# Reordering the first block's mixer: decay softplus beside the forget gates, weight splits moved ahead of other work, rotary between two softmaxes

## The chip, the cores and the metric

The program runs on one core of one Trainium2 chip. The time is the device time of one launch in microseconds (us). A smaller time is better.

## The reference, cut to what matters

The network is two layers of a "first block" and then two layers of a second one, on 256 tokens of width 1024 in float32. The change lies in the mixer of the first block, which runs twice (layer 0 and layer 1). For each layer:

```python
lx, ly, fq, fk, fv, ff, rq, rk, rv, rg = split(rms_norm(x) @ w_in)
# 1. RG-LRU: conv, two gates, a decay, a scan
xc  = causal_conv(lx)
r, i = sigmoid(xc @ w_r + b_r), sigmoid(xc @ w_i + b_i)
a   = exp(-8 * r * softplus(-lam));  u = sqrt(1 - a*a) * (i * xc)
lru = scan(h = a*h + u) * gelu(ly)
# 2. forgetting attention, 8 heads of 64
c   = cumsum(log_sigmoid(ff + b_f))
fox = softmax(fq @ fk.T / 8 + c_q - c_k, causal) @ fv
# 3. retention, 4 heads, on rotary(rq), rotary(rk), rv, gated by silu(rg)
mix = concat(lru, fox, ret) @ w_out
# then cross attention over mem: mem @ w_ck, mem @ w_cv, ...
```

The softplus of the vector `lam` (256 values) depends on a parameter alone. The products `mem @ w_ck` and `mem @ w_cv` do not depend on the mixer, and the kernel runs them in between its steps.

## The kernel before

Every weight matrix is streamed from HBM in one fixed order as "slots" of 1024 x 256 numbers, each slot in two halves of 512 KB. A half passes four stations. SyncE's queue copies it to one of four `raw` buffers. ScalarE writes its rounded high part `w_hi` (`split_hi`, L837). VectorE writes the rest `w_lo` (`split_lo`, L1331). TensorE then multiplies it in three products (high by high, low by high, high by low, L286). One half of a slot is 24 matmuls. All buffers form a ring of four halves: `raw` is loaded again when the `w_lo` of the half four places back is made, and `w_hi` and `w_lo` are written again when TensorE has finished the half four places back.

Each engine has its own program, in order, and the engines meet by semaphores only. In the scalar and the vector program `ahead(name)` makes the split of the slot *after* `name`, so where this call stands decides when the next slot is ready, and what stands behind it on the same engine. In the mixer the slots come as ..., `fv0`, `fv1`, `rv`, `ck0` to `ck3`, `cv0` to `cv3`, `wo0`, ...; the eight `ck`/`cv` slots are the "memory slots".

TensorE's order around the change, in either kernel: `f`, `fv0`, `fv1`, 8 small products for the cumulative sum (L415), `rv`, the LRU's gate products (L432), `ck0`, `ck1`, `ck2`, two products that rotate `rq` and `rk` (L439), and then a pipelined loop over the heads of the forgetting attention. Turn n of that loop makes the scores of head n (L451), turns the probabilities of head n-1 (L363), and multiplies those of head n-2 with the values (L358, L359); `ck3` stands in turn 1 and `cv0` in turn 4. After the loop comes retention, with `cv1`, `cv2` and `cv3` in between.

ScalarE before: `out_rows` of `rv` (L952), four sigmoids (L981), split of `ck1`, then softplus of `lam` as Abs (L984), Exp (L986) and Ln (L988), wait for VectorE's `lam_scaled`, Exp and Tanh of the decay (L991, L992), `read_memory_slot(0)` (L970) and split of `ck2`, Sqrt (L996), Gelu (L997), wait for `lru_made`, `y_hi` (L999), read of slot 1 and split of `ck3`. In the loop: exponentials of head n (L1008, L1009), copy of the turned probabilities (`fox_copy`, L1016), read of slot 2 and split of `cv0` in turn 1, read of slot 3 and split of `cv1` in turn 4.

VectorE before: split of `ck0`, convolution (L1523, L1528), split of `ck1`, the end of the softplus (L1533 to L1539), split of `ck2`, LRU (L1542 to L1554), low half of its output, split of `ck3`, rotary of q and k (L1565 to L1568, each three operations), then the softmax of each head (L1580 to L1586, L1446), with the split of `cv0` after head 1 and that of `cv1` after head 4.

`misc[0]` is the PSUM bank into which both the rotated q and the attention's first output go, so the values of head 0 may be written only after the rotary has read it.

Of the kernel before, what the change touches and what calls it, by code (L numbers as in the profile page):

```python
# [99 lines left out]
def build(nc, A):  # L100
# [181 lines left out]
    def tensor_program():  # L282
# [107 lines left out]
        for L in range(DEPTH):  # L390
# [63 lines left out]
            def fox_turn(h):  # L454
                T.wait_ge(*probs_made.at(head + h + 1))
                causal_turn(bank[4 + h % 2], logit[h % 2][:, 0, :]).then_inc(*turned.next())
# [9 lines left out]
            for n in range(8 + 2):  # L466
                if n < 8:
                    fox_scores(n)
                if n in (1, 4):
                    memory_slot(3 + n // 4)  # L470
                if 1 <= n < 9:
                    fox_turn(n - 1)
                if n >= 2:
                    fox_values(n - 2)


            T.wait_ge(*rot_made.at(2 * L + 2))
            for h in range(4):
# [350 lines left out]
    def scalar_program():  # L829
# [106 lines left out]
        for L in range(DEPTH):  # L936
# [19 lines left out]

            AC.wait_ge(*f_read.at(L + 1))
            AC.activation(f8[:, 1, :], f8[:, 0, :], ACT.Abs, bias=small[0:8, SM1["fox_b"]]).then_inc(*f_abs.next())
            AC.wait_ge(*f_abs.last())
            AC.activation(f8[:, 1, :], f8[:, 1, :], ACT.Exp, scale=-1.0).then_inc(*f_exp.next())  # L960
            AC.wait_ge(*f_exp.last())
            AC.activation(f8[:, 1, :], f8[:, 1, :], ACT.Ln, bias=one[0:8]).then_inc(*f_ln.next())
            ahead(at("fv1"))
            out_rows(11, "fv1")
# [18 lines left out]
            memory_slot(0)  # L983
            AC.activation(stat[:, 0, 0:2], small_1("lam"), ACT.Abs).then_inc(*own.next())  # L984
            AC.wait_ge(*own.last())
            AC.activation(stat[:, 0, 0:2], stat[:, 0, 0:2], ACT.Exp, scale=-1.0).then_inc(*own.next())  # L986
            AC.wait_ge(*own.last())
            AC.activation(stat[:, 0, 0:2], stat[:, 0, 0:2], ACT.Ln, bias=one).then_inc(*lam_ln.next())  # L988
            AC.wait_ge(*lam_scaled.at(L + 1))
# [6 lines left out]
            AC.activation(lru_u, lru_u, ACT.Sqrt)  # L996
            AC.activation(lru_g, proj[:, 8, :, :], ACT.Gelu_apprx_tanh).then_inc(*gelu_made.next())  # L997
            AC.wait_ge(*lru_made.at(L + 1))
            AC.activation(y_hi[:, 0:2, :], lru_h, ACT.Copy).then_inc(*lru_hi.next())  # L999
            memory_slot(2)  # L1000

# [16 lines left out]
            for n in range(8 + 2):  # L1018
                if n < 8:
                    exps(n, logit[n % 2][:, 0, 0:S], logit[n % 2][:, 0, S:S + P])  # L1020
                if n in (1, 4):
                    memory_slot(3 + n // 4)
                if 1 <= n < 9:
                    fox_copy(n - 1)
                if n >= 2 and n % 2:
                    h = n - 2
                    AC.wait_ge(*values_made.at(head + h + 1))
                    AC.activation(y_hi[:, 2 + h // 2, :], misc[(h // 2) % 2][:, 0, :], ACT.Copy).then_inc(*y_hi_made.next())
# [290 lines left out]
    def vector_program():  # L1319
# [149 lines left out]
        for L in range(DEPTH):  # L1469
# [45 lines left out]


            lx = proj[:, 7, :, :]
            V.wait_ge(*proj_out.at(9 * L + 8))
# [12 lines left out]
            ahead(at("ck0"))  # L1531
            st = lambda n: stat[:, n, 0:2]
            V.tensor_scalar(st(1), small_1("lam"), -1.0, 0.0, ALU.mult, ALU.max).then_inc(*own.next())  # L1533
            V.wait_ge(*own.last())
            V.wait_ge(*lam_ln.at(L + 1))
            V.tensor_tensor(st(1), st(1), st(0), ALU.add).then_inc(*own.next())
            V.wait_ge(*own.last())
            V.tensor_scalar(st(2), st(1), -8.0, None, ALU.mult)
            V.tensor_scalar(st(3), st(1), 8.0, None, ALU.mult).then_inc(*lam_scaled.next())  # L1539
            ahead(at("ck1"))  # L1540
            V.wait_ge(*decay_made.at(L + 1))
            V.tensor_tensor(lru_u, lru_a, lru_a, ALU.mult).then_inc(*own.next())  # L1542
            V.wait_ge(*own.last())
            V.scalar_tensor_tensor(lru_u, lru_u, 1.0, lru_t, ALU.add, ALU.mult).then_inc(*root_in.next())
            V.tensor_tensor(lru_i, lru_i, xc, ALU.mult).then_inc(*own.next())
            V.wait_ge(*own.last())
# [7 lines left out]
            V.tensor_tensor(lru_h, lru_h, lru_g, ALU.mult).then_inc(*lru_made.next())  # L1554
            V.wait_ge(*lru_made.last())
            low_half(y_lo[:, 0:2, :], lru_h, y_hi[:, 0:2, :], lru_hi.at(L + 1), own)
            ahead(at("ck2"))


            for n in range(2):  # L1560
                dst, other = (lru_a, lru_t)[n], (lru_u, lru_h)[n]
# [28 lines left out]
            for n in range(8 + 2):  # L1590
                if n < 8:
                    fox_softmax(n)
                if n in (1, 4):
                    ahead(at("ck3" if n == 1 else "cv0"))
                if n >= 2 and n % 2:
                    h = (n - 2) // 2
                    low_half(y_lo[:, 2 + h, :], misc[h % 2][:, 0, :], y_hi[:, 2 + h, :], y_hi_made.at(8 * L + h + 1), y_made)
# [615 lines left out]
```

## Time and profile before

| | us |
|---|---|
| time, median of 3 runs | 2316.05 |
| lowest and highest | 2312.98, 2322.48 |
| the profiled execution's own time | 2330.04 |
| its span | 2328.6 |
| mean granted TensorE clock | 0.976 |

TensorE is busy for 94% of the span, VectorE for 61%, ScalarE for 48%. The span is what the profiler's records cover; the execution's own time is 1.4 us longer. The stages around the change lie at about 87 to 160 us (layer 0) and 583 to 657 us (layer 1). Times of a row count from the start of the span.

### The profile page before, as it was taken

To read this page: it belongs to the slowest core of one execution; us is meant where nothing else is said; L and a number is where in the kernel's file an instruction comes from. 1 tells how busy PE (TensorE), PEld (TensorE's weight loads), DVE (VectorE), ACT (ScalarE), POOL (GpSimd) and SP (SyncE) were. 2 spreads that over 40 slices of the span, in tenths; PEclk is the share of its full clock that TensorE was granted. 3 is DMA by queue.
4 is the path that set the end of the run, shared out by engine and by line. 5 is a ranking of instruction groups with operands and counts; after the bars stand their busy time and mean duration, and the time that the engine had idled before them with its cause. 6 is when DMAs were issued, how large, how long until landed. Compare 5 with 4: busy or idle time off the path is not lost.

```text
span 2328.6 us, 41302 instructions
## 1 busy us (share of the span) xinstructions
PE 2194.7 (94%) x17598; PEld 2099.7 (90%) x17598; DVE 1427.4 (61%) x2184; ACT 1118.1 (48%) x1726; POOL 91.0 (4%) x95
## 2 busy tenths in 40 slices
PE   6889899999889899999998999999999999999999
PEld 6868789999768799989997888999999988888999
DVE  5654666556547566566568567656566575667664
ACT  4554444434645454444445555544444445455443
POOL 4100000000000000000000000000000000000000
PEclk9989999999989999999999999999999998999999
DMA  5423246645324255645655223555556543234664
GB/s 211 156 78 127 88 142 202 213 145 184 107 73 146 95 177 193 205 159 183 200 179 163 84 90 125 180 189 186 180 188 199 167 160 109 93 121 149 194 191 160
DMA packets 98488, 360.37 MB, mean 155 GB/s; under 512 B 11136, under 2 KB 11149, under 8 KB 97920
## 3 DMA queue, kind: packets, MB, share of 16 engines
q1 hardware_dynamic: 96192, 349.22, 46.2%
q0 software_dynamic: 1680, 5.35, 0.7%
q8 instruction: 139, 2.28, 0.4%
q10 hardware_dynamic: 432, 3.15, 0.3%
q14 instruction: 45, 0.37, 0.0%
HBM read 356.61 MB, written 3.43 MB: 155 GB/s over the span
## 4 chain that ended last, share of the span: by engine, by line
PE 78%; DVE 14%; ACT 6%; issue 2%; DMA 0%; POOL 0%; ACTq 0%; DVEq 0%; SPq 0%; POOLq 0%
PE bank L286 69%; DVE w_lo L1331 3%; ACT w_hi L837 2%; PE bank L358 2%; DVE x L1393 1%; DVE xn_lo L1353 1%; DVE sq L1389 1%; PE bank L696 1%; PE bank L363 1%; DVE sq L1911 1%; PE bank L359 1%; DVE rinv L1711 1%; PE bank L354 0%; DMA raw<-in_stream 0%; DVE rinv L1383 0%
## 5 line engine op out<-in xcount | busy, mean ns | idle before, releaser
L1331 DVE TENSOR_TENSOR w_lo<-raw,w_hi 128x1024 fp32r<-128x1024 f32 x664 | 797.5, 1236 | 419.7 <-ACT w_hi L837 419.0
L286 PE MATMUL bank<-xn_hi,w_hi 128*128 128x256 f32 x3168 | 898.5, 284 | 50.2 <-DVE xn_lo L1353 43.2
L286 PE MATMUL bank<-xn_lo,w_hi 128*128 128x256 f32 x3168 | 888.1, 280 | 0.0
L286 PE MATMUL bank<-xn_hi,w_lo 128*128 128x256 f32 x3168 | 887.9, 280 | 0.0
L837 ACT ACTIVATE w_hi<-raw 128x1024 fp32r<-128x1024 f32 x664 | 672.1, 1049 | 245.4 <-PE bank L286 232.8
L286 PEld LDWEIGHTS bank<-xn_hi,w_hi 128*128 128x128 f32 x3168 | 602.8, 190 | 60.5 <-issue 46.8
L286 PEld LDWEIGHTS bank<-xn_lo,w_hi 128*128 128x128 f32 x3168 | 601.5, 190 | 1.6 <-issue 1.4
L286 PEld LDWEIGHTS bank<-xn_hi,w_lo 128*128 128x128 f32 x3168 | 601.1, 190 | 0.0
L286 PE MATMUL bank<-hid_hi,w_lo 128*128 128x256 f32 x1056 | 295.0, 279 | 0.0
L286 PE MATMUL bank<-hid_hi,w_hi 128*128 128x256 f32 x1056 | 295.0, 279 | 0.0
L286 PE MATMUL bank<-hid_lo,w_hi 128*128 128x256 f32 x1056 | 295.0, 279 | 0.0
L286 PEld LDWEIGHTS bank<-hid_hi,w_hi 128*128 128x128 f32 x1056 | 199.7, 189 | 0.0
L286 PEld LDWEIGHTS bank<-hid_hi,w_lo 128*128 128x128 f32 x1056 | 199.0, 188 | 0.0
L286 PEld LDWEIGHTS bank<-hid_lo,w_hi 128*128 128x128 f32 x1056 | 199.0, 188 | 0.0
L893 ACT ACTIVATE hid_hi<-act_t 128x512 fp32r<-128x512 f32 x66 | 41.7, 632 | 195.3 <-DVE act_t L1407 195.3
L889 ACT ACTIVATE act_t<-act_t 128x512 f32<-128x512 f32 x66 | 41.8, 633 | 187.3 <-DVE act_t L1402 187.3
L286 PE MATMUL bank<-y_hi,w_hi 128*128 128x256 f32 x384 | 108.8, 283 | 10.4 <-DVE w_lo L1331 5.2
L286 PE MATMUL bank<-y_lo,w_hi 128*128 128x256 f32 x384 | 107.8, 281 | 0.0
L286 PE MATMUL bank<-y_hi,w_lo 128*128 128x256 f32 x384 | 107.8, 281 | 0.0
L1955 POOL TENSOR_TENSOR sq<-sq 128x512 f32<-128x512 f32 x39 | 54.4, 1395 | 1329.0 <-ACT sq L848 1328.1
L286 PEld LDWEIGHTS bank<-y_hi,w_hi 128*128 128x128 f32 x384 | 73.4, 191 | 12.9 <-issue 8.1
L1407 DVE TENSOR_TENSOR act_t<-act_t,bank 128x512 f32<-128x512 f32 x66 | 45.4, 687 | 52.9 <-PE bank L286 52.9
(351 smaller groups left out, 2820.2 us busy)
## 6 DMA issues: line engine op xcount, KB each, us to landing
raw<-in_stream SPq DMA_DIRECT2D x664, 512.0 KB, 4.2
skew<-vec POOLq DMA_DIRECT2D x12, 192.0 KB, 4.0
table<-skew POOLq DMA_DIRECT2D x1, 1408.0 KB, 7.3
con<-in_con ACTq DMA_DIRECT2D x1, 1029.0 KB, 14.9
x<-in_x ACTq DMA_DIRECT2D x1, 1024.0 KB, 6.8
xn<-in_mem ACTq DMA_DIRECT2D x1, 1024.0 KB, 11.6
out<-x SPq DMA_DIRECT2D x4, 256.0 KB, 3.4
logit<-in_small POOLq DMA_DIRECT2D x3, 288.5 KB, 2.9
```

Of the source, the lines that this page charges most:

```text
L286: m = T.matmul(out, a, b, start=first and j == 0, stop=True, skip_group_check=True)
L358: T.matmul(out, v_of(0), pT[:, 0:S], start=first, stop=False, skip_group_check=True)
L359: return T.matmul(out[:, P:S], v_of(1), pT[:, S:S + P], start=False, stop=last, skip_group_check=True)
L363: m = T.transpose(dst[:, to * P:(to + 1) * P], src[:, frm:frm + P], c("ident"))
L696: T.matmul(out[:, LATE], q[:, P:S], k, start=True, stop=True)
L837: AC.activation(w_hi[m % RING], raw[m % RING], ACT.Copy).then_inc(*hi_done.next())
L889: AC.activation(act_t, act_t, ACT.Silu).then_inc(*silu_made.next())
L893: AC.activation(hid_hi[:, 2 * j:2 * j + 2, :], act_t, ACT.Copy).then_inc(*hid_hi_made.next())
L1331: V.tensor_tensor(w_lo[m % RING], raw[m % RING], w_hi[m % RING].bitcast(F32), ALU.subtract).then_inc(*lo_done.next())
L1353: m = V.scalar_tensor_tensor(xn_lo[:, k, :], x[:, k, :], gain[:, k:k + 1], xn_hi[:, k, :].bitcast(F32), ALU.mult, ALU.subtract)
L1407: V.tensor_tensor(act_t, act_t, dense[1], ALU.mult).then_inc(*up_read.next())
L1955: G.tensor_tensor(sq[:, 0:2, :], sq[:, 0:2, :], sq[:, pair_of(b), :], ALU.add).then_inc(*summed.next())
```

## The change

The arithmetic stays the same; only the order on three engines changes, and it does so in both layers.

ScalarE: the softplus of `lam` moves up and is interleaved with the forget gates' own Abs, Exp and Ln (L958 to L962). The read of slot 1 and the split of `ck3` move ahead of the wait for `lru_made`; the read of slot 2 and the split of `cv0` follow that wait directly, ahead of the loop. The read of slot 3 and the split of `cv1` move from turn 4 to turn 2, between the exponentials of head 2 and the copy of head 1.

VectorE: the end of the softplus moves ahead of the convolution. The split of `ck2` moves behind the first two operations of the LRU, the split of `ck3` ahead of the low half, and the split of `cv0` ahead of the loop. The rotary of q follows the softmax of head 0, that of k the softmax of head 1, and the split of `cv1` the softmax of head 2.

TensorE: its wait for the rotary moves from the start of retention to turn 2 of the loop, ahead of the values of head 0.

```diff
 tensor
+                if n == 2:
+                    T.wait_ge(*rot_made.at(2 * L + 2))
                 if n >= 2:
                     fox_values(n - 2)
-            T.wait_ge(*rot_made.at(2 * L + 2))
 scalar
             AC.activation(f8[:, 1, :], f8[:, 0, :], ACT.Abs, bias=small[0:8, SM1["fox_b"]]).then_inc(*f_abs.next())
+            AC.activation(stat[:, 0, 0:2], small_1("lam"), ACT.Abs).then_inc(*own.next())
...
             AC.activation(f8[:, 1, :], f8[:, 1, :], ACT.Exp, scale=-1.0).then_inc(*f_exp.next())
+            AC.wait_ge(*own.last())
+            AC.activation(stat[:, 0, 0:2], stat[:, 0, 0:2], ACT.Exp, scale=-1.0).then_inc(*own.next())
...
             AC.activation(f8[:, 1, :], f8[:, 1, :], ACT.Ln, bias=one[0:8]).then_inc(*f_ln.next())
+            AC.wait_ge(*own.last())
+            AC.activation(stat[:, 0, 0:2], stat[:, 0, 0:2], ACT.Ln, bias=one).then_inc(*lam_ln.next())
             ahead(at("fv1"))
...
             memory_slot(0)
-            (the same three activations of lam)
             AC.wait_ge(*lam_scaled.at(L + 1))
...
             AC.activation(lru_g, proj[:, 8, :, :], ACT.Gelu_apprx_tanh).then_inc(*gelu_made.next())
+            memory_slot(2)
             AC.wait_ge(*lru_made.at(L + 1))
             AC.activation(y_hi[:, 0:2, :], lru_h, ACT.Copy).then_inc(*lru_hi.next())
-            memory_slot(2)
+            memory_slot(3)
...
                     exps(n, logit[n % 2][:, 0, 0:S], logit[n % 2][:, 0, S:S + P])
-                if n in (1, 4):
-                    memory_slot(3 + n // 4)
+                if n == 2:
+                    memory_slot(4)
                 if 1 <= n < 9:
                     fox_copy(n - 1)
 vector
             ahead(at("rv"))
+            (wait for lam_ln; the four small operations of the softplus)
             (convolution)
             ahead(at("ck0"))
-            (the four small operations of the softplus, with the wait for lam_ln)
-            ahead(at("ck1"))
             V.wait_ge(*decay_made.at(L + 1))
             V.tensor_tensor(lru_u, lru_a, lru_a, ALU.mult).then_inc(*own.next())
             V.wait_ge(*own.last())
             V.scalar_tensor_tensor(lru_u, lru_u, 1.0, lru_t, ALU.add, ALU.mult).then_inc(*root_in.next())
+            ahead(at("ck1"))
...
             V.wait_ge(*lru_made.last())
+            ahead(at("ck2"))
             low_half(y_lo[:, 0:2, :], lru_h, y_hi[:, 0:2, :], lru_hi.at(L + 1), own)
-            ahead(at("ck2"))
-            for n in range(2):
+            ahead(at("ck3"))
+            def rotary(n):
...
                 if n < 8:
                     fox_softmax(n)
-                if n in (1, 4):
-                    ahead(at("ck3" if n == 1 else "cv0"))
+                if n < 2:
+                    rotary(n)
+                if n == 2:
+                    ahead(at("cv0"))
```

## Rows read from the trace of the kernel before

**Rows 1.** The page: its span, TensorE's share, the chain that ended last.
```profile
span 2328.6 us, 41302 instructions
...
PE 2194.7 (94%) x17598; PEld 2099.7 (90%) x17598; DVE 1427.4 (61%) x2184; ACT 1118.1 (48%) x1726; POOL 91.0 (4%) x95
...
PE 78%; DVE 14%; ACT 6%; issue 2%; DMA 0%; POOL 0%; ACTq 0%; DVEq 0%; SPq 0%; POOLq 0%
```
**Rows 2.** Timeline of TensorE, layer 0: start, duration, operation, idle before and its releaser.
```profile
106.51 1.99 PE L432 MATMUL bank<-lru,small 128*128 128x256 f32 x8
...
121.17 0.36 PE L286 MATMUL bank<-mem_hi,w_hi 128*128 128x256 f32 x1 [1.76 <-DVE w_lo L1331]
...
132.41 0.35 PE L286 MATMUL bank<-mem_hi,w_hi 128*128 128x256 f32 x1 [2.96 <-DVE w_lo L1331]
...
148.88 0.69 PE L358 MATMUL bank<-probT,proj 128*64 128x256 f32 x1
...
151.93 0.58 PE L286 MATMUL bank<-w_hi,mem_hi 128*128 128x256 f32 x1
```
**Rows 3.** Timeline of TensorE, layer 1.
```profile
589.66 1.99 PE L415 MATMUL bank<-act_t,rows 8*128 8x256 f32 x8 [0.97 <-DVE act_t L1508]
...
649.08 0.58 PE L286 MATMUL bank<-w_hi,mem_hi 128*128 128x256 f32 x1
```
**Rows 4.** Timeline of ScalarE, layer 0.
```profile
108.64 1.57 ACT L981 ACTIVATE lru<-bank,small 128x256 f32<-128x256 f32 x4
...
111.98 0.21 ACT L984 ACTIVATE stat<-small 128x2 f32<-128x2 f32 x1
112.21 1.28 ACT L986 ACT_TABLE_LOAD   x1
...
115.33 1.28 ACT L991 ACT_TABLE_LOAD   x1
...
118.24 0.58 ACT L970 ACTIVATE proj<-bank 128x512 f32<-128x512 f32 x1
...
120.73 1.28 ACT L996 ACT_TABLE_LOAD   x1
...
125.45 0.63 ACT L997 ACTIVATE lru<-proj 128x512 f32<-128x512 f32 x1
...
140.62 0.51 ACT L1008 ACTIVATE logit<-logit,stat 128x256 f32<-128x256 f32 x1 [1.57 <-DVE stat L1584]
...
141.51 0.57 ACT L970 ACTIVATE probT<-bank 128x512 f32<-128x512 f32 x1
...
143.88 0.47 ACT L1016 ACTIVATE probT<-bank 128x384 f32<-128x384 f32 x1
```
**Rows 5.** Timeline of VectorE, layer 0.
```profile
104.93 1.52 DVE L1528 SCALAR_TENSOR_TENSOR lru<-proj,small,lru 128x255 f32<-128x255 f32 x3
...
115.69 0.17 DVE L1539 TENSOR_SCALAR stat<-stat 128x2 f32<-128x2 f32 x1
...
126.19 0.69 DVE L1548 TENSOR_TENSOR lru<-lru,lru 128x512 f32<-128x512 f32 x1 [2.10 <-ACT lru L997]
...
128.22 0.69 DVE L1554 TENSOR_TENSOR lru<-lru,lru 128x512 f32<-128x512 f32 x1
...
131.04 2.36 DVE L1331 TENSOR_TENSOR w_lo<-raw,w_hi 128x1024 fp32r<-128x1024 f32 x2 [0.67 <-ACT w_hi L837]
133.32 0.69 DVE L1565 TENSOR_TENSOR lru<-proj,cos 128x512 f32<-128x512 f32 x1
...
135.25 0.69 DVE L1565 TENSOR_TENSOR lru<-proj,cos 128x512 f32<-128x512 f32 x1
...
137.18 0.42 DVE L1580 CUSTOM_DVE_ANT_0 logit<-bank,xn 128x256 f32<-128x256 f32 x1
...
139.74 0.42 DVE L1580 CUSTOM_DVE_ANT_0 logit<-bank,xn 128x256 f32<-128x256 f32 x1
```
**Rows 6.** Stretches of layer 0: length, busy time by engine, granted clock, DMA share, GB/s.
```profile
144.00:156.00 12.00, 11.07 (x38) 8.41 (x39) 6.89 (x28) 6.54 (x19) 0.00 (x0) 0.50 0.27 87
156.00:174.00 18.00, 15.46 (x86) 11.56 (x85) 7.21 (x29) 6.85 (x23) 0.00 (x0) 0.89 0.20 60
```

More of the change, by code:

```diff
@@ L983, in scalar_program @@
             memory_slot(0)
-            AC.activation(stat[:, 0, 0:2], small_1("lam"), ACT.Abs).then_inc(*own.next())
             AC.wait_ge(*own.last())
-            AC.activation(stat[:, 0, 0:2], stat[:, 0, 0:2], ACT.Exp, scale=-1.0).then_inc(*own.next())
-            AC.wait_ge(*own.last())
-            AC.activation(stat[:, 0, 0:2], stat[:, 0, 0:2], ACT.Ln, bias=one).then_inc(*lam_ln.next())
             AC.wait_ge(*lam_scaled.at(L + 1))
@@ L1514, in vector_program @@
             ahead(at("rv"))
+            st = lambda n: stat[:, n, 0:2]
+            V.wait_ge(*lam_ln.at(L + 1))
+            V.tensor_scalar(st(1), small_1("lam"), -1.0, 0.0, ALU.mult, ALU.max).then_inc(*own.next())
+            V.wait_ge(*own.last())
+            V.tensor_tensor(st(1), st(1), st(0), ALU.add).then_inc(*own.next())
+            V.wait_ge(*own.last())
+            V.tensor_scalar(st(2), st(1), -8.0, None, ALU.mult)
+            V.tensor_scalar(st(3), st(1), 8.0, None, ALU.mult).then_inc(*lam_scaled.next())
             lx = proj[:, 7, :, :]
@@ L1531, in vector_program @@
             ahead(at("ck0"))
[L1532 to L1539, printed above, removed]
-            ahead(at("ck1"))
             V.wait_ge(*decay_made.at(L + 1))
```

## The prediction

> **What bounds the kernel now.** I read the page first. TensorE is busy for 94% of the span and carries 78% of the chain that ended last [rows 1], so a change in order can win only where TensorE stands still, or where it runs sparse work while other engines set the pace. Then the timeline of TensorE through layer 0's mixer [rows 2]. It shows two full stops for a weight split: 1.76 us ahead of `ck2` (121.17) and 2.96 us ahead of `ck3` (132.41). After `ck3` comes a stretch of small products for the attention heads, until `cv0` starts at 151.93. The chain of work in that stretch alternates between VectorE's softmax and ScalarE's exponentials. So the quantity to work out is the start of `cv0`. Layer 1 repeats the pattern, with `cv0` at 649.08 [rows 3]. After `cv0` the two kernels issue the same work in the same order, so what is won up to there is kept.
>
> Third, the timelines of ScalarE and VectorE [rows 4, 5]. From the sigmoids at 108.64 to `cv0` they are the chain: the split of `ck2` on ScalarE is behind the softplus of `lam` and the decay, the split of `ck3` behind `y_hi`, and the eight heads behind both splits and the rotary. I take the sigmoids as the starting mark: before, mark to `cv0` is 151.93 - 108.64 = 43.29 us.
>
> **What is removed on ScalarE.** Abs, load, Exp, load, Ln of `lam` fill 111.98 to 115.33, 3.35 us, two table loads of 1.28 us among them [rows 4]. Beside the forget gates the lam operations share those loads. The load at L991 stays, as sigmoid and exponential already need separate loads here. The decay therefore runs 3.35 us sooner after the mark.
>
> The Trainium skill ("ScalarE: Activation LUTs", What ACT_TABLE_LOAD costs) prices every switch of table at a load of about 1.28 us plus a drain of about 1.38 us. By this the removed piece would be worth some 2.8 us more per layer, an estimate from that page. The trace does not agree: from 112.21 to 115.33 the rows leave 3.12 us for two loads and two activations, no more than the 2.56 us of the loads and the activations themselves [rows 4]. The measurement decides.
>
> **What it adds.** (a) VectorE does four small operations, 0.17 us each [rows 5], before the convolution instead of in an idle spot. Serially 0.68 us; with the usual overlap I take 0.56. In layer 0 the convolution ends at 106.45 (104.93 + 1.52) and TensorE's gate products begin at 106.51 [rows 2, 5], so nothing hides this: +0.56 us. What waits for it is the gate products, the sigmoids and everything behind them. (b) Three small activations enter the forget-gate chain on ScalarE. Abs and Exp of `lam`, 0.2 us each, stand ahead of the gates' Ln. In layer 0 there is still work of `fv1` on TensorE to cover them; in layer 1 TensorE already waits 0.97 us for `c_ready` (589.66) [rows 3], so they add 0.4 us there. The 0.56 us of (a) I take as covered in layer 1, because `rv` ends later than the convolution once the sums are late. Bounds for (a) and (b) together per layer: 0 if an idle spot covers them, 1.1 if neither is covered. I take 0.56 and 0.40.
>
> **The new chain, mark to `cv0`, leg by leg** [rows 4, 5]:
> - Sigmoids and split of `ck1`: 111.98 - 108.64 = 3.34.
> - Table load and Exp/Tanh of the decay: 118.24 - 115.33 = 2.91.
> - Read of slot 0, split of `ck2`: 120.73 - 118.24 = 2.49.
> - Sqrt and Gelu, each with its load: 2 x (1.28 + 0.63), with hand-overs 3.87. `root_in` is there by then, since VectorE makes it during the split of `ck2`. The 1.5 us stop of before at the Sqrt goes.
> - VectorE from Gelu to `lru_made`: 0.11 + 128.22 + 0.69 - 126.19 = 2.83, and 0.06 hand-over.
> - Split of `ck3`: 133.32 - 131.04 = 2.28. ScalarE's half of it is done in the meantime, as it has been moved ahead of the wait.
> - Low half: 0.69 less 0.08 overlap, 0.60. Split of `cv0`: 2.28. ScalarE's half follows `y_hi` and the read of slot 2, and ends before VectorE needs it.
> - Softmax 0: 139.74 - 137.18 = 2.56. Rotary q: 135.25 - 133.32 = 1.93. Softmax 1: 2.56. Rotary k: 1.93. Moving the rotary therefore saves nothing: the 3.86 us stand on the same engine in the same chain, only later. Its gain would be in filling VectorE's idle time during the exponentials, but `fox_softmax` waits for them inside, so the rotary stands behind that wait.
> - Softmax 2 up to its exponentials: 140.62 - 139.74 = 0.88; these, 141.51 - 140.62 = 0.89.
> - Read of slot 3 and split of `cv1`, now ahead of `fox_copy(1)`: 143.88 - 141.51 = 2.37. Behind this on ScalarE stands the copy, 0.47 and 0.05 hand-over, and TensorE's values of head 1 wait for the copy. This is the new wait.
> - Values of head 1 and scores of head 4: 151.93 - 148.88 = 3.05 [rows 2], at the low clock as before [rows 6].
>
> Sum: 3.34 + 2.91 + 2.49 + 3.87 + 2.83 + 0.06 + 2.28 + 0.60 + 2.28 + 2.56 + 1.93 + 2.56 + 1.93 + 0.88 + 0.89 + 2.37 + 0.52 + 3.05 = 37.35 us, against 43.29. That is 5.94 less; after the additions 5.38 in layer 0 and 5.54 in layer 1.
>
> On TensorE this reads so [rows 2]. `ck1` ends at 121.17 - 1.76 = 119.41 now, so with the 0.56 `ck2` could start at about 119.9. Its splits end on ScalarE at 109.20 + 8.74 = 117.9, the first half 1 us sooner, and VectorE adds 1.2 to it: 118.1, in time. The slots `ck0` and `ck1` take 5.6 us each (108.2 to 119.4), so `ck2` ends at 125.5. The rotation and two heads' scores take 2.6 (from 126.8 to 132.41 - 2.96 = 129.45), and end at 128.1. `lru_made` is at 109.20 + 8.74 + 3.87 + 2.89 = 124.7, so the first half of `ck3` is ready at 125.9 and the second at 127.0, and `ck3` follows at once. That is 4.3 us before the 132.41 of now. The small products then wait more, and `cv0` starts at about 146.5 instead of 151.93. Values 0 now wait for the rotary of k, made at 124.7 + 2.28 + 0.60 + 2.28 + 2.56 + 1.93 + 2.56 + 1.93 = 138.9; values 1 can run from 143.5 only, so this new wait has some 4.5 us of room and isn't last. Transfers hide: the raw halves of `cv1` can be issued at about 129, when the low parts of `cv0` are made, and are split at 141. The split of `cv1` no longer stands between softmax 4 and 5, but it was under `cv0` there. Nothing is won or lost by that.
>
> So: -5.38 - 5.54 = -10.9 us. The profiled execution has a span of 2328.6 and its own time of 2330.0; it would become 2319. It is 14 us above the median of the runs, and I carry the difference over: 2316.05 - 10.9 = 2305.1.
>
> **Unknown: the clock.** From 144 to 156 TensorE was granted 0.50, that is 1.2 of 2.4 GHz, after a stretch of small products with short stops; it rose to full speed during `cv0` [rows 6]. The new order has the same kind of stretch ahead of `cv0`, only earlier. I take the same cost. Bounds: if the rise comes at once with `cv0`, the 4.1 us from 151.93 to 156 shrink by half, -2 per layer; if it comes as much later, +2. With the additions' bounds this is -16 to -6 in all; as the two layers draw separately, the forecast's own range is -8 to -14, 2302 to 2308.
>
> **Rivals.**
> 1. *The waits come back in the new places.* ScalarE's read of slot 2 needs the end of `ck2`, at 125.5, while ScalarE is free for it at 125.3. There is no room here: each us by which `ck2` is late moves all behind it, the split of `cv0`, both softmaxes, the split of `cv1` in front of `fox_copy(1)`. With `ck2` late by 2 to 3 us, as it is now (it starts 1.3 us later today), the gain is about 2.7 per layer: 2311. For it: the chain has two more hand-overs between engines than before. Against: `ck2`'s low half has 1.6 us of room.
> 2. *The clock stays up.* With both full stops gone TensorE has no long pause before `cv0`. At 2.4 GHz the 3.05 us of values and scores shrink by half, 1.5, and `cv0` gains 2.0: 3.5 per layer, -17.9 in all: 2298. Against: the rows show 0.50 from 144 on, after stops that were shorter than either of the two removed; those before it in the new order are as long.
> 3. *The low clock lasts: slower than before.* The sparse stretch from `ck3` to `cv0` stays about as long as it was. If the clock should not rise in `cv0` but stay at 1.2 GHz through the 18 us that are at 0.89 now, their 15.5 us of TensorE work [rows 6] grow by up to 12 us a layer: 2305 + 24 = 2329. It decides from 5.5 us a layer. Against: `cv0` is dense work and lifted the clock in the trace.
> 4. *No effect within the run*: the order is different but what bounded it, two softmaxes' hand-overs, is the same: 2316. It needs ScalarE's 3.35 us to be worth nothing, while the stops ahead of `ck2` and `ck3` name the splits behind it.
>
> **Chances.** Forecast 0.72, rival 1 0.14, rival 2 0.07, rival 3 0.04, rival 4 0.03. 0.5% is 11.6 us, about what a measurement of this kernel can tell from no change, so faster by more begins at 2304.5. That lies 0.6 us below my forecast: of its 0.72 I count 0.33 as faster and 0.39 as same. Faster 0.33 + 0.07 = 0.40; same 0.39 + 0.14 + 0.03 = 0.56; slower 0.04. The range leaves out 3, 4 and most of 2, and reaches to rival 1: 2299 to 2312.
>
> **What would show it.** Right: ScalarE's 3.35 us between the split of `ck1` and the decay gone, with two table loads fewer a layer; no stop at `ck2` and `ck3`; `cv0` at 146.5 and near 638; values 1 released by ScalarE's copy at 143.5; the gate products of layer 0 begun 0.56 us later; the wait for `c_ready` in layer 1 grown to 1.4 us. Wrong: a stop ahead of `ck3` released by VectorE; `cv0` later than 149; a granted clock that differs from 0.50 ahead of `cv0`; a stretch after `cv0` that is longer than the 22 us of now, which would mean that softmax 4 or 5 became late.

## The result and the profile after

| | before | after |
|---|---|---|
| median of 20 runs each, us | 2323.48 (2312.37 to 2338.06) | 2316.59 (2301.87 to 2325.69) |
| ratio, 95% interval | | 0.9962 [0.9947, 0.9978] |
| span of the profiled execution | 2328.6 | 2318.3 |
| granted clock | 0.976 | 0.977 |

The change makes the kernel some 0.4% faster, 5 to 12 us. My ratio, 2305.1 / 2316.05 = 0.9953, lies in that interval. My absolute time of 2305 and its range up to 2312 miss the measured 2316.59. Why is the subject below.

The page of after, as [rows 1]. It has four instructions fewer, the four table loads, two in each layer:

```profile
span 2318.3 us, 41298 instructions
...
PE 2189.7 (94%) x17598; PEld 2097.2 (90%) x17598; DVE 1427.1 (62%) x2184; ACT 1112.2 (48%) x1722; POOL 91.0 (4%) x95
...
PE 78%; DVE 13%; ACT 6%; issue 2%; DMA 0%; POOL 0%; ACTq 0%; DVEq 0%; SPq 0%; POOLq 0%
```

TensorE in layer 0, against [rows 2]. `ck2` and `ck3` have no stop any more. `ck3` starts at 128.25 (I said 128.1). The stops now lie between the heads: 2.66 us ahead of the turning of head 1's probabilities (L363), 1.37 ahead of the values of head 0, released by the rotary (L1573), and 0.58 ahead of the values of head 1, released by ScalarE's copy.

```profile
107.51 1.89 PE L432 MATMUL bank<-lru,small 128*128 128x256 f32 x8
...
128.25 0.39 PE L286 MATMUL bank<-mem_hi,w_hi 128*128 128x256 f32 x1
...
137.82 0.55 PE L363 MATMUL bank<-con,logit 128*128 128x128 f32 x3 [2.66 <-DVE logit L1450]
139.74 1.11 PE L358 MATMUL bank<-probT,proj 128*64 128x256 f32 x2 [1.37 <-DVE lru L1573]
...
144.26 1.11 PE L358 MATMUL bank<-probT,proj 128*64 128x256 f32 x2 [0.58 <-ACT probT L1020]
...
147.31 0.58 PE L286 MATMUL bank<-w_hi,mem_hi 128*128 128x256 f32 x1
```

The gate products (107.51) come 12.47 us after the first of the small sums, against 11.15 before. In this profile it isn't the convolution that sets them, which is over at 106.66, but `rv`: 28 of its 48 matmuls run at 0.21 us each, at the low clock, against 13 in before, and the gate products follow its last one directly. In two more profiles of after the distance is 11.68 us, and there the convolution ends last.

The same in layer 1, against [rows 3]: the wait for the sums has grown from 0.97 to 1.15 us, and `cv0` starts at 629.12. I had said near 638. Of these 9 us, 7 are the pace of layer 0's feed-forward network, described below, and not the change.

```profile
575.54 0.69 PE L415 MATMUL bank<-act_t,rows 8*128 8x256 f32 x2 [1.15 <-DVE act_t L1512]
...
629.12 0.58 PE L286 MATMUL bank<-w_hi,mem_hi 128*128 128x256 f32 x1
```

ScalarE in layer 0, against [rows 4]:

```profile
109.86 1.57 ACT L988 ACTIVATE lru<-bank,small 128x256 f32<-128x256 f32 x4
...
113.35 1.28 ACT L994 ACT_TABLE_LOAD   x1
...
116.26 0.57 ACT L977 ACTIVATE proj<-bank 128x512 f32<-128x512 f32 x1
...
118.75 1.28 ACT L999 ACT_TABLE_LOAD   x1
...
121.98 0.63 ACT L1000 ACTIVATE lru<-proj 128x512 f32<-128x512 f32 x1
...
125.47 0.63 ACT L1003 ACTIVATE y_hi<-lru 128x512 fp32r<-128x512 f32 x1 [0.48 <-DVE lru L1558]
...
141.37 0.57 ACT L977 ACTIVATE logit<-bank 128x512 f32<-128x512 f32 x1
...
143.74 0.47 ACT L1020 ACTIVATE probT<-bank 128x384 f32<-128x384 f32 x1
```

The table load of the decay follows 3.49 us behind the sigmoids' start instead of 6.69 (115.33 - 108.64). Sqrt and Gelu, each with its load, take 3.86 us from 118.75 to the end of Gelu at 122.61. The Trainium skill's 1.38 us of drain at each switch ("ScalarE: Activation LUTs", What ACT_TABLE_LOAD costs) isn't in this trace either: the loads take 1.28 us and the next activation starts 0.02 behind.

VectorE in layer 0, against [rows 5]. The four small operations stand at 102.27, the split of `ck2` at 117.82 between the LRU's operations, the two blocks of the rotary at 133.19 and 137.67, each behind a softmax.

```profile
102.27 0.17 DVE L1523 TENSOR_SCALAR stat<-small 128x2 f32<-128x2 f32 x1
...
105.14 1.52 DVE L1540 SCALAR_TENSOR_TENSOR lru<-proj,small,lru 128x255 f32<-128x255 f32 x3
...
117.82 2.36 DVE L1335 TENSOR_TENSOR w_lo<-raw,w_hi 128x1024 fp32r<-128x1024 f32 x2
...
124.75 0.69 DVE L1558 TENSOR_TENSOR lru<-lru,lru 128x512 f32<-128x512 f32 x1
125.47 2.36 DVE L1335 TENSOR_TENSOR w_lo<-raw,w_hi 128x1024 fp32r<-128x1024 f32 x2
...
130.62 0.42 DVE L1585 CUSTOM_DVE_ANT_0 logit<-bank,xn 128x256 f32<-128x256 f32 x1
...
133.19 0.69 DVE L1570 TENSOR_TENSOR lru<-proj,cos 128x512 f32<-128x512 f32 x1
...
137.67 0.69 DVE L1570 TENSOR_TENSOR lru<-proj,cos 128x512 f32<-128x512 f32 x1
...
142.92 2.36 DVE L1335 TENSOR_TENSOR w_lo<-raw,w_hi 128x1024 fp32r<-128x1024 f32 x2 [0.68 <-ACT w_hi L838]
```

From the sigmoids to `cv0` it is 147.31 - 109.86 = 37.45 us in layer 0, and 37.45 in layer 1 too; the legs had summed to 37.35. So the stretch that I forecast is as forecast, and the whole time is not.

### The profile page after: what moved, and what is told of

Same layout as the page of the kernel before. It is cut to its first block, busy times and chain, and to the rows that moved or that the text cites. A ratio compares the mean times of both kernels' runs of the same rounds, so it can differ in the third digit from the quotient of the medians.

```text
span 2318.3 us, 41298 instructions
## 1 busy us (share of the span) xinstructions
PE 2189.7 (94%) x17598; PEld 2097.2 (90%) x17598; DVE 1427.1 (62%) x2184; ACT 1112.2 (48%) x1722; POOL 91.0 (4%) x95
## 4 chain that ended last, share of the span: by engine, by line
PE 78%; DVE 13%; ACT 6%; issue 2%; DMA 0%; POOL 0%; ACTq 0%; DVEq 0%; SPq 0%; POOLq 0%
PE bank L286 69%; DVE w_lo L1335 3%; ACT w_hi L838 2%; PE bank L358 1%; DVE x L1397 1%; DVE sq L1393 1%; DVE xn_lo L1357 1%; PE bank L697 1%; DVE sq L1918 1%; PE bank L363 1%; PE bank L359 1%; DVE rinv L1718 1%; DVE y_lo L1345 0%; PE bank L354 0%; DVE scale L1373 0%
```

## Two things behind the mixer: a pace, and the clock

The unchanged kernels were profiled twice more. The table gives distances in us between marks of TensorE's program. "Sums" is the start of the small products for the cumulative sum (L415); `wo0` is marked by its second half, where TensorE stops for the low half of retention's output.

```
                     span     layer 0: sums-cv0  cv0-cv1  sums-wo0   layer 1: sums-cv0  cv0-cv1  sums-wo0
before               2328.6        56.57   22.25   113.43          59.42   19.99   113.89
before, 2nd          2313.5        56.57   21.31   111.31          59.39   20.11   114.09
before, 3rd          2306.9        56.56   21.26   111.07          59.27   21.20   113.90
after                2318.3        52.27   21.36   107.05          53.58   22.57   110.87
after, 2nd           2313.6        51.21   21.58   107.16          53.53   22.16   110.31
after, 3rd           2305.4        51.22   21.45   107.00          54.20   22.29   110.87
```

**The pace.** The spans of the kernel before differ by 22 us, and its two mixers together by 2. Stretches of 40 us in the two feed-forward networks of the first block show where the rest comes from, 340 to 380 and 850 to 890 us (columns as [rows 6]; the x behind PE's busy time counts the matmuls that overlap the stretch). Before, first profile:

```profile
340.00:380.00 40.00, 40.00 (x342) 40.00 (x342) 23.87 (x25) 17.72 (x21) 1.87 (x4) 1.00 0.63 209
850.00:890.00 40.00, 40.00 (x355) 40.00 (x355) 24.40 (x27) 19.59 (x24) 0.00 (x0) 1.00 0.60 196
```

Before, third profile:

```profile
340.00:380.00 40.00, 40.00 (x356) 40.00 (x355) 25.29 (x28) 17.73 (x21) 2.13 (x4) 1.00 0.68 209
850.00:890.00 40.00, 40.00 (x342) 40.00 (x341) 24.12 (x25) 18.14 (x23) 0.00 (x0) 1.00 0.61 187
```

After, first profile:

```profile
340.00:380.00 40.00, 40.00 (x355) 40.00 (x355) 25.16 (x26) 19.53 (x23) 1.58 (x3) 1.00 0.65 214
850.00:890.00 40.00, 40.00 (x342) 40.00 (x342) 23.43 (x24) 18.14 (x23) 0.00 (x0) 1.00 0.58 187
```

TensorE is never idle, is granted the full clock, and does 342 or 355 matmuls. From start to start they are 117.8 or 113.3 ns apart. No profile of any kernel here shows anything in between, a network runs at one pace from end to end, and the same program shows another pattern in each execution. A feed-forward network is 33 slots of 48 = 1584 matmuls, so 4.5 ns make 7 us, and the program has six such networks. In the three profiles of before, four, two and two of the six are at the slow pace. That accounts for 14 of the 15 us between the first and the second; the third is another 7 us shorter than the second at the same count, which stays unexplained. So the pace is the larger part of the scatter between executions, and it is not the change: in the first pair of profiles layer 0's network took 7 us less after, and layer 1's 7 us more.

**The clock.** In layer 1 the stretch from `cv0` to `cv1` is 20.0 to 21.2 us before and 22.2 to 22.6 after. It has two parts. The first is the last head's turn, from the turning of its probabilities to `cv1`. In layer 1, before and then after:

```profile
666.31:669.07 2.76, 2.76 (x15) 1.90 (x15) 0.59 (x2) 1.23 (x3) 0.00 (x0) 1.00 0.03 6
```
```profile
647.49:651.69 4.20, 4.20 (x16) 2.87 (x16) 0.70 (x2) 1.96 (x4) 0.00 (x0) 0.54 0.02 4
```

The work is the same, but most of it is granted 1.2 instead of 2.4 GHz. The other two profiles give 2.8 and 2.8 us before, 4.0 and 4.0 after. The softmax chain ahead of it is unchanged: the last four heads are turned 2.82, 2.89 and 2.56 us apart in both kernels. The second part is `cv0` itself, where 23 of 48 matmuls are 0.21 us apart, against 11 and 13 in the first two profiles of before and 24 in the third.

The low clock at the last head is not peculiar to after. Of the six turns in three profiles (two layers each) before has it in one, layer 0 of the first (4.04 us at 0.58), and after in five, all but layer 0 of the first. That makes the new order a likely cause, but with three profiles each it isn't shown.

## Experiments

The measure is the distance from the sigmoids to `cv0`, given for layer 0 and layer 1. Before it is 43.29 and 43.28 us, after 37.45 and 37.45. A ratio is the time against the kernel before, timed beside it, with its 95% interval. Each diff shows only the lines that tell the change.

**The softplus alone.** The kernel before with only the activations of `lam` and VectorE's four operations moved:

```diff
+            AC.activation(stat[:, 0, 0:2], small_1("lam"), ACT.Abs).then_inc(*own.next())   # beside L958
...
-            AC.activation(stat[:, 0, 0:2], small_1("lam"), ACT.Abs).then_inc(*own.next())   # L984
```


> The kernel before with only the softplus of lam moved beside the forget gates (ScalarE and VectorE); all splits and the rotary stay where they were. Measure: from the start of the sigmoids to the start of cv0 (43.29 us before, 37.45 after). Leg-by-leg theory: all later work moves up by the 3.35 us removed from ScalarE, so 39.9 us, and the gate products of layer 0 begin later by half a us; time -2.8 us a layer, -5.5 in all. Rival (the wait just moves): VectorE or TensorE takes up the slack, 42 us or more, time unchanged. Rival (the dense stretches' pace decides the whole time): the stretch is 39.9 us but the whole time may lie anywhere within 7 us of that.

The distance is 40.06 and 40.08 us; ratio 0.9978 [0.9951, 1.0006]. The 3.35 us come through as 3.2. `ck2` has no stop; `ck3` still has one of 2.12 us in layer 1, and in layer 0 of 1.06:

```profile
129.91 0.35 PE L286 MATMUL bank<-mem_hi,w_hi 128*128 128x256 f32 x1 [1.06 <-DVE w_lo L1332]
```

**All but the softplus.** The kernel after with the lines of `lam` put back:

```diff
             memory_slot(0)
+            AC.activation(stat[:, 0, 0:2], small_1("lam"), ACT.Abs).then_inc(*own.next())
...
             ahead(at("ck0"))
+            V.tensor_scalar(st(1), small_1("lam"), -1.0, 0.0, ALU.mult, ALU.max).then_inc(*own.next())
```


> The kernel after with only the softplus of lam put back where it was. Leg-by-leg theory: sigmoids to cv0 = 37.45 + 3.35 = 40.8 us, and the stop ahead of ck2 is back with 1.5 to 2 us, while ck3 has none or one under 1 us; time -2.5 us a layer against before, -5 in all. Rival: the moves of the splits are worth nothing without lam: 43 us.

The distance is 40.65 and 40.64 us, and the stop ahead of `ck2` is back at 1.77 in layer 0. The ratio of 1.0004 [0.9973, 1.0035] shows no gain, and its interval still holds the 5 us that were expected. In the measured stretch the two halves of the change add up: 3.2 for the softplus and 2.6 for the rest make 5.8 of 5.84.

**The rotary back** ahead of the softmax of head 0:

```diff
+            for n in range(2):
+                rotary(n)
             for n in range(8 + 2):
                 if n < 8:
                     fox_softmax(n)
-                if n < 2:
-                    rotary(n)
```


> The kernel after with the rotary of q and k again ahead of the softmax of head 0. Leg-by-leg theory: the same six operations stand in the same chain, so sigmoids to cv0 stays 37.4 us within 0.3, and the time that of after. Rival (the rotary between two softmaxes fills idle time of VectorE): 1 to 2 us longer a layer.

The distance is 37.69 and 37.65 us, ratio 0.9969 [0.9938, 1.0000]. Moving the rotary between the softmaxes is worth 0.2 us.

**The split of `cv1` back in turn 4:**

```diff
-                if n == 2:
+                if n == 4:
                     memory_slot(4)
...
-                if n == 2:
+                if n == 4:
                     ahead(at("cv0"))
```


> The kernel after with the read of slot 3 and the split of cv1 again in turn 4 on both engines. The copy of head 1's turned probabilities then follows its exponentials directly. If the new wait of values 1 behind that split were the only bound, cv0 would start 2.4 us sooner (35.1 us after the sigmoids). But TensorE itself runs without a stop from the rotary of k (139.7) through values 0, scores 3 and turn 2 up to 143.7, 0.57 us ahead of values 1, so I expect 36.9 us: 0.57 less. cv1's split then lies under cv0 and costs nothing. Whole time -1 us against after, not measurable; rival: +, the split returns between softmax 4 and 5 and delays these.

The distance is 36.37 and 36.80 us, 1.1 and 0.65 less than after, ratio 0.9967 [0.9939, 0.9996]. Layer 1 is as expected, layer 0 half a us better. The values of head 1 no longer wait for ScalarE, but those of head 0 still wait for the rotary:

```profile
138.46 0.55 PE L363 MATMUL bank<-con,logit 128*128 128x128 f32 x3 [1.47 <-DVE logit L1450]
140.39 0.65 PE L358 MATMUL bank<-probT,proj 128*64 128x256 f32 x2 [1.38 <-DVE lru L1573]
142.95 0.90 PE L363 MATMUL bank<-con,logit 128*128 128x128 f32 x3 [0.54 <-DVE logit L1450]
```

**The same programs once more**, for the pace:

> The kernel before, unchanged, profiled once more. Theory of the two paces: every long dense stretch of TensorE runs at one of two spacings, 4.4 ns apart (in the four profiles of before and after and their variants so far 109.6 or 114.0 ns in layer 0's first feed-forward, 109.2 or 113.6 in layer 1's), and the pace is drawn anew in each execution: so another pattern than in the first profile of this kernel (slow, fast, and so on), with about 7 us of span for each feed-forward stretch that differs. Sigmoids to cv0 stays 43.3. Rival (the pace is a property of the kernel's code and its alignment): the same pattern and a span within 3 us of 2328.6.

> The kernel after, unchanged, profiled once more. Theory of the two paces: another pattern of paces than in its first profile, sigmoids to cv0 again 37.4 to 37.5. Rival (a property of the code): the same pattern and a span within 3 us of 2318.3.

Both gave another pattern than their first profile. In the two networks of the first block before had been slow and fast and is now fast and fast; after had been fast and slow and is now slow and slow. The spans are 2313.5 and 2313.6 us. (The averages of 109.6 and 114.0 ns in the expectations lie 4 ns under the spacing that the timeline shows; the difference between the two paces is the same.)

**The rotary inside the softmax**, between the row maxima and the wait for the exponentials:

```diff
                 V.tensor_scalar(s4[:, 1, :], s4[:, 0, :], -0.125, None, ALU.mult).then_inc(*max_made.next())
+                if h < 2:
+                    rotary(h)
                 V.wait_ge(*exp_made.at(head + h + 1))
```


> The kernel after, with the rotary of q and k issued inside the softmax of heads 0 and 1, between the row maxima and the wait for ScalarE's exponentials, where VectorE stands idle for 1.05 us. Leg-by-leg theory: softmax with the rotary in it takes 0.86 + 1.93 + 0.68 = 3.5 us instead of 2.56 + 1.93 = 4.5, so 1.0 less for each of two heads: sigmoids to cv0 = 35.4 us instead of 37.45; the whole time -4 us against after, about -13 against before. Rival (another engine takes over: TensorE's run of values 0, scores 3, turn 2): 36 us or more.

The distance is 35.36 and 35.14 us, ratio 0.9932 [0.9906, 0.9958]. VectorE now does the rotary during the exponentials; softmax and rotary take 132.95 - 129.60 = 3.35 us instead of 4.5:

```profile
129.60 0.42 DVE L1585 CUSTOM_DVE_ANT_0 logit<-bank,xn 128x256 f32<-128x256 f32 x1
...
130.36 0.69 DVE L1570 TENSOR_TENSOR lru<-proj,cos 128x512 f32<-128x512 f32 x1
...
132.29 0.16 DVE L1593 RECIPROCAL stat<-stat 128x2 f32<-128x2 f32 x1
...
132.95 0.41 DVE L1585 CUSTOM_DVE_ANT_0 logit<-bank,xn 128x256 f32<-128x256 f32 x1
```

**The rotary inside the softmax and the split of `cv1` in turn 4.**

> As the kernel with the rotary inside the two softmaxes, and the split of cv1 again in turn 4 on ScalarE and VectorE. Values 1 then no longer wait behind that split. Theory: TensorE becomes the bound from turn 1 on: turn 1 at the end of softmax 1, values 0, scores 3, turn 2, values 1, scores 4 without a stop, 8 us at the low clock: sigmoids to cv0 = 35.2 to 35.6 us if the clock is low there, under 35 if it is high. Rival (chain through the split is what bounds): 33 us.

The distance is 32.33 us in layer 0 and 34.29 in layer 1, ratio 0.9933 [0.9899, 0.9967]. The 2 us between the layers go with the clock: granted 1.00 from 134 us up to `cv0` in layer 0, 0.50 from 616 us up to `cv0` in layer 1. At the low clock I had expected 35.2 to 35.6. TensorE does run without a stop up to `cv0` in layer 1, but from 613.37 on only, 6.72 us and not 8, as its clock falls on the way (0.73 up to 616).

**After again, timed.**

> The kernel after, unchanged, for more timed runs beside the kernel before on one chip. If the sum of the legs is the whole effect: 10.8 us less, a ratio of 0.9953. If something is given back behind cv0 in every execution: 0.9962 or above again.

The ratio is 0.9982 [0.9963, 1.0000]. This leaves out the full sum, 0.9953, which the first interval still held; a ratio of 0.9965 lies in both. So something is given back outside the forecast stretch.

**The four operations behind the split of `ck1`,** with both of the above:

```diff
             ahead(at("ck0"))
+            V.wait_ge(*lam_ln.at(L + 1))
+            V.tensor_scalar(st(1), small_1("lam"), -1.0, 0.0, ALU.mult, ALU.max).then_inc(*own.next())
...
             V.wait_ge(*decay_made.at(L + 1))
```


> Rotary inside the softmaxes, split of cv1 in turn 4, and the four small VectorE operations of the softplus moved from ahead of the convolution to behind the split of ck1, where VectorE waits for the decay anyway. Theory: convolution's end to TensorE's gate products is as before the change, so the first product of the sums to the gate products takes 11.15 us in layer 0 instead of 11.68; sigmoids to cv0 unchanged at 32.3 (high clock) to 34.5 us (low clock). Rival: the decay's Exp and Tanh are now late, since they wait for these four operations behind the split of ck1: up to 1.5 us longer from the sigmoids.

From the sums to the gate products it is 11.14 us in layer 0 again, against 11.68 where the convolution ends last behind the four operations, so they do cost 0.54 us there. But the rival came true, and dearer than its bound of 1.5 us: the decay's table load on ScalarE waits for them.

```profile
115.25 1.28 ACT L994 ACT_TABLE_LOAD   x1 [2.07 <-DVE stat L1543]
```

The distance is 37.40 and 37.37 us, 5.1 more than the 32.33 of the high clock. The wait is 2.07 of it; the other 3 are the low clock ahead of `cv0`, as best3 below shows. The ratio is 0.9948 [0.9927, 0.9969].

**Idle products against the low clock.** `keep_busy` lets TensorE multiply ones by ones into a free bank; nobody reads the result. In the kernel after:

```diff
+                if n == 2:
+                    keep_busy(14, kv_out.at(8 * L + 3), dense[0])
                 if 1 <= n < 9:
                     fox_turn(n - 1)
                 if n == 2:
+                    keep_busy(6, None, dense[0])
                     T.wait_ge(*rot_made.at(2 * L + 2))
```


> The kernel after with idle products added on TensorE in its two stops of turn 2: 14 ahead of the turn of head 1 (stop of 2.66 us now) and 6 ahead of the wait for the rotary (1.37 us now), into a bank that is free. Clock theory: the granted clock stays at 1.00 up to cv0; values 1, scores 4 then take 1.5 us less and cv0 2.4 us less: sigmoids to cv0 = 35.9 us, and cv0's 48 products 5.9 us instead of 8.2 to 8.4. Rival: the clock falls nevertheless, and the added products at 0.21 us each delay head 1's turn: 37.5 us or more.

The distance stays, 37.44 and 37.44 us, ratio 0.9965 [0.9943, 0.9987]. The clock stays up longer (1.00 from 138 to 141 us, where after has 0.71), but still falls before `cv0`:

```profile
138.00:141.00 3.00, 2.26 (x14) 1.60 (x15) 2.58 (x8) 0.32 (x1) 0.00 (x0) 1.00 0.00 0
141.00:147.50 6.50, 4.25 (x15) 2.63 (x14) 3.97 (x12) 4.64 (x13) 0.00 (x0) 0.65 0.34 107
```

The same in the tighter order of best2, with 7 idle products in turn 2 and 2 in turn 3 of the loop:

> As the kernel with the four small operations behind the split of ck1, plus 7 idle products on TensorE ahead of the turn of head 1 and 2 ahead of the turn of head 2. Clock theory: both layers keep the high clock to cv0: sigmoids to cv0 32.3 us in both, cv0's 48 products 5.9 us; whole time 2 to 4 us under the same kernel without them. Rival: no difference beyond 1 us.

The distance is 34.32 and 34.30 us against best2's 37.4, and `cv0` to `cv1` takes 18.84 us in both layers against 22.08 and 21.23; ratio 0.9919 [0.9891, 0.9947]. The 7 us ahead of `cv0` in best3, then in best2:

```profile
136.00:143.00 7.00, 5.87 (x33) 3.88 (x34) 4.78 (x20) 3.68 (x15) 0.00 (x0) 1.00 0.03 8
```
```profile
140.00:147.00 7.00, 7.00 (x21) 4.34 (x19) 2.71 (x13) 3.10 (x11) 0.00 (x0) 0.50 0.01 2
```

**What layer 1 gives back.**

> The kernel before, profiled a third time. If what after loses behind cv0 in layer 1 is steady and not a draw: cv0 to cv1 in layer 1 again 20.0 to 20.2 us. If the clock is drawn anew in each execution: anything from 20 to 22.6.

From `cv0` to `cv1` layer 1 takes 21.20 us. So the distance isn't steady to 0.2 us, as `cv0` had 24 matmuls at the low clock this time, but it is still 1 us under each of after's three, and the last head's turn is at the full clock again.

The kernel after with idle products ahead of the turns of heads 5, 6 and 7:

```diff
+                if n in (6, 7, 8):
+                    keep_busy({6: 4, 7: 5, 8: 9}[n], kv_out.at(8 * L + 4), dense[1])
                 if 1 <= n < 9:
                     fox_turn(n - 1)
```


> The kernel after with idle products added on TensorE in its three stops ahead of the turns of heads 5, 6 and 7 (4, 5 and 9 of them, 0.11 us each at the high clock) into a free bank. If the low clock at the last head is what layer 1 gives back: granted clock 1.00 between the last heads, and cv0 to cv1 21.1 to 21.3 us in layer 1 instead of 22.2 to 22.6, what is left being cv0's own low clock. If the softmax chain is what became longer: no change, or longer by the added products.

`cv0` to `cv1` is 20.48 and 21.02 us, against 21.4 to 21.6 and 22.2 to 22.6 without; ratio 0.9950 [0.9920, 0.9980]. The last heads of layer 1 are at the full clock:

```profile
653.30:656.80 3.50, 3.34 (x21) 2.21 (x22) 1.75 (x9) 1.96 (x7) 0.00 (x0) 1.00 0.00 0
656.80:661.30 4.50, 4.50 (x33) 3.92 (x32) 2.57 (x5) 2.93 (x5) 0.00 (x0) 1.00 0.00 0
```

So the last head's turn was long by the clock and not by the softmax chain. What is left against the 18.8 us of best3 is mostly the low clock in `cv0`.

**The best order.** Rotary inside the softmax, `cv1` in turn 4, idle products; the four operations ahead of the convolution.

> Rotary inside the softmaxes of heads 0 and 1, split of cv1 in turn 4, 7 and 2 idle products ahead of the turns of heads 1 and 2, and the four small operations ahead of the convolution as in the kernel after. Expected: no stop ahead of ck2, sigmoids to cv0 32.3 us in both layers at a granted clock of 1.00, cv0 to cv1 18.9 us; whole time 0.991 to 0.994 of before. Rival: the clock falls in one layer as without the idle products: 34.3 us there.

> As best4, with idle products also ahead of the turns of heads 5, 6 and 7. Expected: no low clock between the last heads and cv1 either; whole time the same as best4 or up to 4 us less. Rival: the added products delay the turns of these heads by up to 0.5 us each.

Both have 32.3 us from the sigmoids to `cv0` in both layers. From `cv0` to `cv1` best4 takes 19.87 and 20.28 us, not the 18.9 that I expected: the low clock is back at the last head, in both layers (3.80 us at 0.61, 4.20 at 0.54). best5 takes 18.84 and 18.85. The ratios are 0.9899 [0.9853, 0.9944] and 0.9888 [0.9846, 0.9930]: 23 and 26 us under before, and faster than after; between the two the timing can't tell. best5's `cv0` in layer 0 starts 32.32 us behind the sigmoids, at the high clock (first matmul 0.38 us, not 0.58):

```profile
142.62 0.38 PE L286 MATMUL bank<-w_hi,mem_hi 128*128 128x256 f32 x1
```

## Why the prediction was right or wrong

- **The base was wrong, and with it the range.** This is the step that failed for the absolute time. "2316.05 - 10.9 = 2305.1" took the median of three runs as the kernel's time. Over 20 runs it is 2323.48, and single executions lie between 2312 and 2338. (The 20 runs of the same kernel beside rot_inside had a median of 2316.08, so even 20 leave some us open, and only the ratio of runs made side by side is steady.) The three and the profiled 2330 already showed 17 us of spread, but my range was made of the effect's bounds alone. The base was 7.4 us too low; the time missed the upper end of the range by 4.6.
- **The legs were right.** They measured 37.45 us in both layers, predicted 37.35. The two stops went as said. From the sums to `cv0`, on average of three profiles each, 56.57 became 51.57 and 59.36 became 53.77, so -5.0 and -5.6, predicted -5.38 and -5.54. The 0.4 us that layer 0 lacks come from the one profile in which `rv` ran long at the low clock; the other two give -5.36. That `rv`'s clock could end last ahead of the gate products was not among my bounds, and `cv0` in layer 0 came at 147.31 instead of 146.5 for it.
- **The additions.** The four operations cost 0.54 us in layer 0 (I took 0.56) and nothing in layer 1. The wait for the sums in layer 1 grew from 0.97 to 1.15 us in three profiles each, so 0.18 and not 0.4. Even that isn't clearly the forget-gate activations: three other kernels that have them there (lam_only, best2 and busy_after) wait 0.94.
- **"What is won up to there is kept" failed in layer 1.** From the sums to `wo0` before has 111.94 and 113.96 us on average, after 107.07 and 110.68: -4.9 and -3.3, together -8.2 and not -10.9. Layer 1 gives back 2.3 us, 1.9 of them between `cv0` and `cv1`, by the low clock in `cv0` and at the last head. I had taken "the same cost" of the clock, with 2 us a layer as bound, and had priced it only up to the end of `cv0`. The sign that I had named for this, a stretch behind `cv0` longer than 22 us, did appear in layer 1 (22.2 to 22.6), but not for the reason that I gave, a late softmax. -8.2 us is 0.9965, and agrees with both timed ratios.
- **The rotary.** It is worth 0.2 us where the change puts it, and 2.1 to 2.3 more inside the softmax, where the leg had placed the gain.
- **The new wait** at the values of head 1 (0.58 us behind ScalarE's copy) was named rightly, but moving the split of `cv1` away saves 1.1 and 0.65 us and not its 2.37: TensorE itself, from the rotary on, was close behind (the stop at values 1 is 0.58 us in layer 0 and 0.57 in layer 1).
- **Rivals.** Rival 1 did not occur: the read of slot 2 started at 126.01, right behind `y_hi`. Rival 2 did not: TensorE was granted 0.50 from 141 us to `cv0`. Rival 3 did not: the clock rose within `cv0`. Rival 4, no effect, had named 2316, and 2316.59 was measured, but that agreement is chance, as it rests on the same base: the ratio's interval leaves out 1, and the stretch is 5.8 us shorter.

Left open: what picks the pace of a dense stretch, what makes up the 7 us between two profiles of before with the same count of slow networks, and whether it is the order or chance that lets layer 1's clock fall at the last head. The timed intervals are 7 to 9 us wide, so they don't fix the effect to better than some 4 us.

## What to carry to other kernels

Add up a reordering leg by leg from one mark to the start of the next dense stretch, each leg from a row. That came out within 0.1 us for this change, where the whole time could not tell the parts apart; it missed by 0.9 us in the variant where TensorE's clock fell later than I had assumed (rot_inside_cv1). Look at the granted clock behind the mark as well as ahead of it, as part of the gain can be given back there. Put work of the same engine between the request to another engine and the wait for its answer, not behind the wait. And before an absolute time is forecast, ask how far single executions of the kernel lie apart. Three runs are no base for an effect of half a per cent.

## What the hardware showed unexpectedly

- TensorE at full clock and never idle ran a stream of weight load and matmul pairs (128x128 by 256 columns) with a start every 113.3 or every 117.8 ns. The pace was the same through a whole stretch of some 1500 matmuls and different from execution to execution of one program.
- The low clock costs twice: small products between heads take longer (the last head's turn 4.2 us at a mean of 0.54 instead of 2.8), and the dense slot behind them starts slow (`cv0` took 8.0 us with 23 matmuls at 0.21 us, 5.8 with one). With nine idle products of 0.11 us in a tight order the clock stayed at 1.00 up to `cv0` in all six layers of best3, best4 and best5; without them it did so in one of four (best2, rot_inside_cv1). Against best2 that was worth 3 us a layer ahead of `cv0`, and 2.0 and 2.4 us in it. Twenty such products in the order of after saved nothing. They did not decide the clock at the last head: it was full in best3 and low in best4.
- A table load on ScalarE waited 2.07 us together with the activation behind it for VectorE's result (best2), rather than running during that wait.
